# A weight queue that pauses in the second mixer and sends one expert's gate weights earlier

### What is the reference?

```python
p = rms_norm(h, o_norm) @ o_w_in                     # 1024 -> 3088: q, k, v, decay, gate r
o = gla(q, k, v, log_a)                              # 4 heads, key 128, value 256, chunks of 64
o = o * lax.rsqrt(mean(o * o) + eps) * head_gain * silu(r)
h = h + o @ o_w_out
hf = rms_norm(h, m_norm)
# 4 groups of 8 experts; one group for each token, two experts in it
y = 0
for e in range(32):
    hid = silu(hf @ w_gate[e]) * (hf @ w_up[e])      # 1024 -> 256
    y = y + (hid @ w_down[e]) * combine[:, e:e + 1]  # 256 -> 1024
out = rms_norm((h + y)[16:], final_norm)
```

### Which lines change?

In `second_layer_ahead` the wait for the last projection (`oproj` 22) becomes a wait for the mixer's first normed output chunk (`mix_part` 1), and two waits further on in the same list go. Of the second quad's gate, expert 6 is sent ahead of the wait for `lg_done` 4, and expert 7 after it, on the counter `ld_half`; the counts that PE waits for follow.

```diff
@@ -400,13 +400,11 @@
                     gate0(0)
                     sp.wait_ge(s("oproj"), 20)
                     gate0(1)
-                    sp.wait_ge(s("oproj"), 22)
+                    sp.wait_ge(s("mix_part"), 1)
                     gate0(2)
                     up0_apart(2)
-                    sp.wait_ge(s("pt_used"), 8)
                     up0_apart(0)
                     halves_in_1(1, 1)
-                    sp.wait_ge(s("og_done"), 1)
                     set_aside(2)
                     sp.dma_start(slots[2][:, 0, :], down[:, 0, :]).then_inc(s("ld_x2_e2"), 16)
                     sp.wait_ge(s("og_done"), 4)
@@ -419,9 +417,10 @@
                     sp.wait_ge(s("res_done"), 11)
                     up0_apart(3)
                     set_aside(3)
+                    sp.dma_start(slots[3][:, 2, :], gate[:, 6, :]).then_inc(s("ld_s3"), 16)
                     sp.wait_ge(s("lg_done"), 4)
                     up0_apart(1)
-                    sp.dma_start(slots[3][:, 2:4, :], gate[:, 6:8, :]).then_inc(s("ld_s3"), 16)
+                    sp.dma_start(slots[3][:, 3, :], gate[:, 7, :]).then_inc(s("ld_half"), 16)
                     sp.wait_ge(s("half_done"), 3)
                     sp.dma_start(slots[0][:, 1:4, lo], up[:, 5:8, hi]).then_inc(s("ld_s0"), 16)
                     sp.dma_start(slots[0][:, 0, lo], down[:, 8, lo]).then_inc(s("ld_lora"), 16)
@@ -1574,6 +1573,8 @@
 
                 def loaded(u):
                     j = UNIT_SLOT[y][u]
+                    if y == 1 and u == 3:
+                        pe.wait_ge(s("ld_half"), 160)
                     if y == 1 and u in ALONE:
                         pe.wait_ge(s(ALONE[u][0]), ALONE[u][1])
                         return
@@ -1589,7 +1590,7 @@
 
                 def half_gu(u, q, x, ks=range(KD)):
                     if u == 4:
-                        pe.wait_ge(s("ld_half"), 64 + 80 * y)
+                        pe.wait_ge(s("ld_half"), (64, 160)[y])
                     for k in ks:
                         if x == 0 and k % (4 if q else 2) == 0:
                             pe.wait_ge(s("xg_set"), gathers(y, q, k))
@@ -1650,7 +1651,7 @@
                             for b in range(2):
                                 ins = pe.matmul(ps[:, 4 + b, :], ones[0:1, :], fnb[0:1, 512 * b:512 * b + 512], start=True, stop=True)
                             ins.then_inc(s("gx"), 1)
-                            pe.wait_ge(s("ld_half"), 160)
+                            pe.wait_ge(s("ld_half"), 176)
                             half_gu(3 * q + 1, q, 1, range(0, 4))
                             pe.wait_ge(s("gln"), 2)
                             keep_busy(2, 4)
```

### Where does the old version spend its time?

How to read it: one execution, slowest core, us unless ns; L and a number is a source line. 1 busy time by engine, 2 the same in 40 slices (tenths; PEclk the granted TensorE clock), 3 DMA queues, 4 the chain that set the end, 5 groups by cost and what they waited for, 6 DMA issues and landing times.

```text
span 777.4 us, 16715 instructions
## 1 busy us (share of the span) xinstructions
PE 720.6 (93%) x7448; PEld 458.9 (59%) x7448; DVE 324.5 (42%) x688; ACT 206.7 (27%) x415; POOL 31.9 (4%) x99
## 2 busy tenths in 40 slices
PE   9999999999989998999999999999998996786696
PEld 7778787658646464554648746774764553343342
DVE  7476977535353422333235065532345321221222
ACT  2574577215100000000041454530420000000003
POOL 7006000000000000000000000000000000000000
PEclk9999999999999998999999999999999998999899
DMA  8644113499999999999999634378499999999994
GB/s 264 203 106 143 56 57 112 163 415 418 386 420 418 421 420 421 418 419 422 411 343 370 209 103 171 134 250 321 144 376 420 418 421 419 421 423 420 420 402 155
DMA packets 73832, 241.62 MB, mean 311 GB/s; under 512 B 10072, under 2 KB 37838, under 8 KB 54687
## 3 DMA queue, kind: packets, MB, share of 16 engines
q1 hardware_dynamic: 73550, 240.00, 79.7%
q10 hardware_dynamic: 208, 0.54, 0.2%
HBM read 239.48 MB, written 1.05 MB: 309 GB/s over the span
## 4 chain that ended last, share of the span: by engine, by line
PE 63%; DMA 11%; DVE 4%; issue 1%; SPq 1%; ACT 0%; ACTq 0%
PE ps L1606 12%; PE ps L1933 10%; PE ps L1442 7%; PE ps L1544 7%; PE ps L1690 6%; PE ps L1559 5%; DMA M<-in_m_w_up_dram 4%; DMA M<-in_m_w_down_dram 4%; DMA M<-in_m_w_gate_dram 3%; PE ps L1081 2%; DVE H L2548 1%; PE ps L1457 1%; PE ps L1755 1%; PE ps L1552 1%; PE ps L1827 1%
## 5 line engine op out<-in xcount | busy, mean ns | idle before, releaser
L1606 PE MATMUL ps<-M 128*32 128x256 f32 x2008 | 122.9, 393 | 14.1 <-DMA M<-in_m_w_gate_dram 7.7
L1606 PEld LDWEIGHTS ps<-M 128*32 128x32 f32 x2008 | 65.8, 113 | 69.1 <-issue 15.4
L1135 PE MATMUL ps<-M 128*128 128x272 f32 x352 | 85.3, 397 | 0.0
L1933 PE MATMUL ps<-M 128*128 128x256 f32 (+2 forms) x288 | 79.9, 434 | 0.0
L1544 PEld LDWEIGHTS ps<-M 128*128 128x128 f32 x608 | 71.5, 192 | 12.6 <-issue 12.2
L1544 PE MATMUL ps<-M 128*128 128x128 f32 x608 | 77.0, 278 | 0.0
L1135 PEld LDWEIGHTS ps<-M 128*128 128x128 f32 x352 | 65.6, 190 | 15.3 <-issue 1.7
L1690 PE MATMUL ps<-M 128*32 128x512 f32 x448 | 60.2, 686 | 15.1 <-DMA M<-in_m_w_down_dram 15.1
L1559 PE MATMUL ps<-M 128*128 128x512 f32 (+1 forms) x120 | 62.6, 645 | 5.4 <-DVE H L2548 5.4
L1933 PEld LDWEIGHTS ps<-M 128*128 128x128 f32 x288 | 53.7, 190 | 22.6 <-issue 15.6
L2545 DVE TENSOR_TENSOR H<-H,ps 128x512 f32<-128x512 f32 x60 | 41.2, 687 | 51.8 <-PE ps L1559 51.6
(11 more groups left out here) (467 smaller groups left out, 850.3 us busy)
## 6 DMA issues: line engine op xcount, KB each, us to landing
M<-in_m_w_gate_dram SPq DMA_DIRECT2D x29, 2048.0 KB, 18.4
M<-in_m_w_up_dram SPq DMA_DIRECT2D x22, 2048.0 KB, 22.0
M<-in_m_w_down_dram SPq DMA_DIRECT2D x21, 2048.0 KB, 21.9
M<-in_m_w_down_dram SPq DMA_DIRECT2D x14, 1024.0 KB, 17.5
M<-in_o_w_in_dram SPq DMA_DIRECT2D x12, 1024.0 KB, 9.3
M<-in_e_w_in_dram SPq DMA_DIRECT2D x11, 1024.0 KB, 5.8
M<-in_m_w_up_dram SPq DMA_DIRECT2D x8, 1024.0 KB, 18.1
M<-in_m_w_up_dram SPq DMA_DIRECT2D x15, 512.0 KB, 6.3
```

Source lines behind the costliest of these rows:

```text
L1135: ins = pe.matmul(ps[:, n % 4, 0:T], wringE[:, (n // 2) % 4, k, (n % 2) * P:(n % 2) * P + P], (xnE if n else xuE)[:, k], start=(k == 0), s ...
L1606: ins = pe.matmul(ps[32 * e:32 * e + 32, 3 * x, 0:FF], xgT[q % 2][:, k, 32 * e:32 * e + 32], w, start=(k == 0), stop=(k == KD - 1))
L1933: ins = pe.matmul(ps[rows, unit % 4, 0:n], lhs(k), rhs(k), start=(k == 0), stop=(k == KD - 1))
```

### How fast was the old version?

| | |
|---|---|
| median of 3 runs | 781.5 us (778.74 to 782.11) |
| profiled execution, its own time | 779.1 us |
| span of its instructions | 777.4 us |
| mean granted clock of TensorE | 0.974 |
| PE busy | 720.6 us, 93% |
| DVE busy | 324.5 us, 42% |
| ACT busy | 206.7 us, 27% |
| read from memory | 239.48 MB |

### What happened to the run time?

Faster: a run takes 0.62% less time than it did.

The changed kernel takes 776.59 us (median of 22 runs, 775.3 to 781.16), the kernel before 782.85 us in 22 runs beside it (777.11 to 786.74). The ratio is 0.9938, 95% interval 0.9921 to 0.9956: 0.62% faster, where 0.24% was forecast. (The ratio is estimated from all runs; the quotient of the two medians alone is 0.9920.) The time lies in the stated range, 0.3 us above its lower end of 776.3. The profiled execution took 775.7 us with a span of 773.9, so 3.4 us less than the one of before.

A forecast was written before the change was run, and what follows sets the result against it. Bound: second-layer expert weights at 420 GB/s, their start set by PE before 560 us. 779.1 - 1.5 (gap) - 0.4 (expert 6) = 777.2 us profiled, 779.6 on the median's scale; range 776.3 to 783.0.

The forecast's parts named there:

- What bounds the kernel: Second layer's experts: weights flow at a fixed 420 GB/s to the end; PE before 560 us decides when that plateau starts.
- The pause costs nothing: Weights held back until about 523 us still end before the queue restarts at 558.7, hidden by two holes; cost 0.
- the two sums that I gave: Time left before the restart after the held-back weights: 1.5 us at 370 GB/s, 4 us at 410 GB/s.
- The gap is a late instruction packet: The 1.52 us PE gap at 520.56 in L1985 is an instruction fetch behind full weight queues; removing it gains 1.5 us.
- My comparison stretch: From 134 to 142 us, DMA idle: PE runs 586 instructions, three packets come, only 0.44 us idle; taken as no gap.
- The size of that term: Gain from removing the PE gap in L1985: 0 to 1.52 us, taken as 1.5.
- more than the sum: Rival: other fetches at 561 to 575 are freed or both upper bounds reached; 776.6, or 779.0 on the median's scale; chance 0.10.
- The term of 0.4 us: Expert 6's gate sent early fills the DMA at 562 to 566 us, 320 against 420 GB/s; 0 to 0.95, taken as 0.4.
- the over 350 that I gave as a sign: In the profile after, the 562 to 566 us windows, shifted by 1.5, should move over 350 GB/s.
- The price: `up0_apart(1)` lands later behind expert 6's gate: PE waits 0.2 us, at most 0.6, at about 568 us; end cost 0.
- The gap stays: Rival: the L1985 gap is no fetch or is late anyhow; 778.7 to 779.1, or 781.3 on the median's scale; chance 0.28.
- the pause is too long: Rival: held-back weights run past the 558.7 restart, 4.8 us at 300 GB/s; 782.0, or 784.4 on the median's scale; chance 0.07.

The follow-up runs named there:

- The longer pause: The changed kernel with the weight queue waiting for `mix_part` 4 instead of `mix_part` 1; 0.9957 of the kernel before.
- both places of the boundary: Packet boundary as in the kernel before, and moved by 64 PE instructions added at the start: 1.0044 on the kernel before, 0.999 on the changed kernel.
- the five kernels with a pause: The change 0.9938; its first hunk only 0.9963; the change with 64 added PE instructions 0.999, with `gate0(2)` sent at `oproj` 22 0.9951, waiting for `mix_part` 4 0.9957.
- the run with the pause alone: The kernel before with only the diff's first hunk, the wait for `mix_part` 1, and gates 6 and 7 sent as a pair; 0.9963, 778.44 us.
- the run with expert 6 alone: The kernel before with only expert 6's gate sent ahead of `lg_done` 4, the queue not paused; 0.9985 of before.

### Why was the prediction right, and what it missed?

*What bounds the kernel.* As read: 420 GB/s in the plateau before and after, the restart 1.97 us earlier, and the last wait for weights 2.2 us earlier.

*The pause costs nothing.* Right, with 4 us of hole left, the better of the two sums that I gave (1.5 and 4). The longer pause shows where the cover ends. (The list that I called six transfers has seven.)

*The gap is a late instruction packet.* Shown from three sides: it moves with the count of instructions, it ends 2.3 to 2.5 us after the packet's transfer starts, and it goes when the weights are held back, at both places of the boundary. The packet itself was seen to come earlier, at 515 to 517. My comparison stretch was read too kindly: it begins at 134 us, just behind the gap of 0.52 us at 133.12, whose packet starts at 130.81 while transfers still flow (131 GB/s from 130 to 132). What stands from it is only that no gap opens further on, where the queues are idle. The rule of the Trainium skill that I weighed ("Runtime: NRT & Kernel Launch", section "Instruction fetch mechanics": the refill is mostly hidden, and PE's store holds 2,048 instructions) does not hold at this boundary: PE stood still with 505 instructions run from 511.5 to 519.5, and the packet before had come at 511.3.

*The size of that term.* This is the step that fell short. I priced the gap at its idle time, "upper 1.52", and took the profiled execution's clock of 1.00 behind it for the rule. It is too small in two ways. The group with the gap takes 2.25 - 0.43 = 1.8 us longer, not 1.5. And in one of six profiles of the kernel before the clock falls behind the gap and costs 2.7 us more, by the same gap of 1.5 us that leaves the clock alone in others. What is shown is that the pause takes both away. From the start of the second group of sums of squares (L1985) to the restart of the queue (L385) it is 38.25 us in all five profiles with a pause (38.24 in one), 39.75 to 40.05 in the six with the gap and the full clock, and 42.78 in the one in which the clock fell: 1.5 to 1.8 us, and 4.5 where the two meet.

That does not yet make the gain. 1.8 us, a sixth of 2.7 and the 0.3 of expert 6 are some 2.6 us, and the gain is 4.9 (0.62% of 782.85; by its interval 3.4 to 6.2). For the rest the clock would have to fall in about half of the executions of before or more. That may be so: in the runs beside the change and beside the experiments 33 of 77 executions of before took over 782 us (13 of 22, 15 of 35 and 5 of 20), and none of the 66 of the five kernels with a pause did. But no execution of the kernel before over 782 us was profiled, and the first layer can cost 2 us as well, as in the run with the pause alone. So how often the clock falls there, and with it about half of the gain, stays open. That the time lies in the range is in part luck: its lower end came from the rival of more than the sum and from the scatter of three runs, and the clock was in no term.

*Expert 6.* The term of 0.4 us was about right as a sum (0.5 us in 19 us of windows) but not as I reasoned it: the 4 us at 320 GB/s were slow transfers and not a hole, since a full queue moves 295 there (303 in the change, at the same point), and not the over 350 that I gave as a sign. The price was as worked out, a wait of 0.32 us for up weights that does not reach the end. From the restart to the last wait it saves some 0.3 us, a difference of means whose ranges overlap. Its own timing, 0.9985, is not clear of 1; the pause alone, 0.9963, and it add up to 0.9948, inside the interval of the change.

*The rivals.* "The gap stays" is refuted; "the pause is too long" did not happen, and was priced too high (4.8 us, where 6.9 us more of pause cost 1.0); "more than the sum" is what came, as far as is known by the clock, and not by a second gap. The chance of 0.17 for faster by over 0.5% was low because I read one execution's clock only.

### What carries over to other kernels?

An idle row of "issue" in the middle of like, small matmuls can be an instruction packet that stands behind the kernel's own weights; adding a few instructions far ahead and seeing whether it moves by as many tells. Where such a stretch lies before a point at which the weight queue would run dry anyway, hold the weights back there. Price an idle gap on PE not only by its length but also by the clock behind it, and look at several executions when the times spread more than the profile explains.

### What the hardware did that I had not expected

The granted clock of PE fell to 0.50 for 6 to 7 us behind a gap of 1.46 us in one execution, and stayed at 1.00 behind gaps of 1.22, 1.43, 1.50, 1.50 and 1.52 us in five others of the same kernel. Behind 2.27 us it fell as well. So in these runs a gap of this length has no fixed price: the fall came or did not come, and was worth 2.7 us where it came. The 4 us from 562.07 us of the run with expert 6 alone, just after the restart, moved 295 GB/s with the DMA at a share of 0.99, against 420 in the plateau. Short packets alone do not explain it: with the longer pause 480 of 612 packets from 548 to 555 us were under 8 KB and 410 GB/s flowed. Why these 4 us are slow stays open.
